# Staged queries, keys and values: two stores per unit, and another placing of attention's half steps

## The diff under test

The staging place keeps its 1024 columns, but queries lie in it as four tiles of (high, low) and values of the last two heads as eight blocks of (high, low), where each half had 512 columns of its own. The store of a unit of queries or keys is two transfers instead of four, of such a unit of values two instead of eight. QS holds for each row of a head dimension both halves beside each other. The reload of queries is still two transfers of 64 rows, and the scores read the tile in the new order. The string of half steps differs in most of its rows.

```diff
+        def stage_q(s):
+            q4 = stage_parts(s).rearrange("p (q a t) -> p q a t", q=4, a=2)
+            return q4[:, :, 0, :], q4[:, :, 1, :]
+        def stage_v(s):
+            m8 = stage_parts(s).rearrange("p (m a e) -> p m a e", m=8, a=2)
+            return m8[:, :, 0, :], m8[:, :, 1, :]
...
 HALF_STEPS = (
-    "0000000000000000000000000000000000000000000000001200110120000010020002001100100000000200000100101210"
-    "2111110120002110000114030100012000012120011002101211120000010010020100101011010100116002111110102001"
+    "0000000000000000000000000000000000000000000000000100101020001000200100011022000000200020000002100110"
+    "2121100001030020104000410001010000102020112011021211110010101011121011000200400300001000011000010000"
...
-                qq = queries(q).rearrange("p (a r t) -> p a r t", a=2, r=2)
+                qq = queries(q).rearrange("p (r a t) -> p a r t", a=2, r=2)
...
-                for a, src in enumerate(stage(s)):
-                    for r in range(2):
-                        rows = src[64 * r:64 * r + 64, :].bitcast(F32)
-                        if kind == "q":
-                            act.dma_start(QS[ft, 4 * c:4 * c + 4, :, a, r, :].rearrange("q d t -> d q t"),
-                                          rows.rearrange("d (q t) -> d q t", q=4))
-                        else:
-                            act.dma_start(KS[ft, c, 64 * a:64 * a + 64, r, :], rows)
+                for r in range(2):
+                    rows = stage_parts(s)[64 * r:64 * r + 64, :].bitcast(F32)
+                    if kind == "q":
+                        act.dma_start(QS[ft, 4 * c:4 * c + 4, :, r, :].rearrange("q d x -> d q x"),
+                                      rows.rearrange("d (q x) -> d q x", q=4))
+                    else:
+                        act.dma_start(KS[ft, c, :, r, :].rearrange("(a d) t -> d a t", a=2),
+                                      rows.rearrange("d (a t) -> d a t", a=2))
...
-                for a, src in enumerate(stage(s)):
-                    for f in range(2):
-                        view = src.rearrange("p (u n) -> p u n", u=2)[:, :, 128 * f:128 * f + 128]
-                        for i in range(2):
-                            act.dma_start(by_head[:, 2 * g + i, :, a, :],
-                                          view[:, i, :].rearrange("p (r e) -> p r e", r=2).bitcast(F32))
+                view = stage_parts(s).rearrange("p (i f x) -> p i f x", i=2, f=2).bitcast(F32)
+                for f in range(2):
+                    act.dma_start(VS[f, c, :, 2 * g:2 * g + 2, :, :].rearrange("p i a e -> p i (a e)"),
+                                  view[:, :, f, :])
...
-                                 QS[j, 4 * c + qt, :, :, :, :].rearrange("d a r t -> d (a r t)"))
+                                 QS[j, 4 * c + qt, :, :, :].rearrange("d r x -> d (r x)"))
```

More of the change, by code:

```diff
@@ L220 @@
 HALF_STEPS = (
-    "0000000000000000000000000000000000000000000000001200110120000010020002001100100000000200000100101210"
-    "2111110120002110000114030100012000012120011002101211120000010010020100101011010100116002111110102001"
-    "0000000001000020100000001000101222100200001000001000010021001220221011000000001000101000015202001000"
-    "0001121103001641202000000030001000101000010001110001010021101201110000010110010000021100000100010020"
-    "0031121021100110100020000000000101100000100101022130421211100011101020110000100000000000001001000011"
@@ L226 @@
-    "0000010100200010103000000000022011102100000010202120000110000001000000000010111001000001100010010000"
-    "1101101000000001002000101001010000010002000003120111001221110011202022000011504100001010100000011000"
+    "0000000000000000000000000000000000000000000000000100101020001000200100011022000000200020000002100110"
+    "2121100001030020104000410001010000102020112011021211110010101011121011000200400300001000011000010000"
+    "0010122001002100000000020000101222100200010000000010000021101220221012000100001000000110112200000010"
@@ L228 @@
+    "1000222100301560310000003000000000020001001001011010010021101201110000010110010000021100000100010020"
+    "0031121021100110101010000000000200100010000100302112222110201100020121110000100000000000010001000011"
+    "0000100100010112001010000000021012111100010000202120000020001101000000000001001010100300000100000000"
+    "2100200010000000200100000100001000010002000003120111001221110011202022000011504100001010100000011000"
     "1011102000101001000000000011002000100011001120010000112020100101001000100001000102001002000212011102"
-    "0021212001000100101010001011011000200100110012201210111200000100101000200110100300100002010022011000"
@@ L230 @@
-    "0010200121001010000000200000001000100011000000020100101110001000010000200100001000000020030000010000"
-    "0000000000202100000100001101011021010000220020010000100020100200010100010002000200101200002100010200"
+    "0021212001000100101010001011011000200100110012201210111200001001002000100100101001000000421010021022"
+    "0100002100010100000001100000001001000011000201000002111000001000000000200100001000011120021000000000"
+    "1000000100000101010002000010001020020000220020010000100020100200010100010002000200101200002100010200"
@@ L232 @@
     "0101200021002000010020200211000100002111110002002200200110000000200210000001100010000101011211302400"
-    "1000000001010011101000011000110100100311201031210000000001010001000100101000100000001001011101002000"
-    "0010100000020101000010000102212102121110020000000000000000000000000000100000000200020100200030101122"
-    "000010011110100000010010021012010000000010011000110210101101200012000310100010003015"
+    "1000000001010011101000011000000203101101130000201001000100110010020010000000100210001100100200000201"
@@ L236 @@
+    "0000000000003000001000010011112122211110011000000000000000000000000001000000000200020100200030101122"
+    "000010011110100010000001201010201000000010011001110101200101020102201001010010002115"
 )
@@ L1439, in stage, with stage_parts @@
             return STG[:, 1024 * s:1024 * s + 512], STG[:, 1024 * s + 512:1024 * s + 1024]
+        def stage_parts(s):
+            return STG[:, 1024 * s:1024 * s + 1024]
+        def stage_q(s):
[4 more added lines that the diff above has]
+            return m8[:, :, 0, :], m8[:, :, 1, :]
         def keys_of(kb):
@@ L1822, in store_qk @@
                     on.wait_ge(*e)
-                act.activation(stage(s)[0], PS[b][:, :], ACT.Identity,
-                               scale=0.125 if kind == "q" else 1.0).then_inc(*inc("qkv_hi", ("qh", u)))
+                if kind == "q":
+                    act.activation(stage_q(s)[0], PS[b][:, :].rearrange("p (q t) -> p q t", q=4), ACT.Identity,
+                                   scale=0.125).then_inc(*inc("qkv_hi", ("qh", u)))
+                else:
+                    act.activation(stage(s)[0], PS[b][:, :], ACT.Identity).then_inc(*inc("qkv_hi", ("qh", u)))
             def store_v(c, u, b, s, sbefore, ft, g):
@@ L1829, in store_v @@
                     on.wait_ge(*e)
-                to = stage(s)[0] if ft == 4 else stage(s)[0].bitcast(F32)
-                act.activation(to, PS[b][:, :], ACT.Copy).then_inc(*inc("qkv_hi", ("qh", u)))
+                if ft == 4:
+                    act.activation(stage_v(s)[0], PS[b][:, :].rearrange("p (m e) -> p m e", m=8), ACT.Copy).then_inc(
+                        *inc("qkv_hi", ("qh", u)))
+                else:
+                    act.activation(stage(s)[0].bitcast(F32), PS[b][:, :], ACT.Copy).then_inc(*inc("qkv_hi", ("qh", u)))
             def put_u(c, u, s, f):
@@ L1839, in put_qk @@
                 on.wait_ge("ql", u)
-                for a, src in enumerate(stage(s)):
-                    for r in range(2):
-                        rows = src[64 * r:64 * r + 64, :].bitcast(F32)
-                        if kind == "q":
-                            act.dma_start(QS[ft, 4 * c:4 * c + 4, :, a, r, :].rearrange("q d t -> d q t"),
-                                          rows.rearrange("d (q t) -> d q t", q=4)).then_inc(*landed(f"s_st{s}", ("qst", u)))
-                        else:
-                            act.dma_start(KS[ft, c, 64 * a:64 * a + 64, r, :], rows).then_inc(*landed(f"s_st{s}", ("qst", u)))
+                for r in range(2):
+                    rows = stage_parts(s)[64 * r:64 * r + 64, :].bitcast(F32)
+                    if kind == "q":
+                        act.dma_start(QS[ft, 4 * c:4 * c + 4, :, r, :].rearrange("q d x -> d q x"),
+                                      rows.rearrange("d (q x) -> d q x", q=4)).then_inc(*landed(f"s_st{s}", ("qst", u)))
+                    else:
+                        act.dma_start(KS[ft, c, :, r, :].rearrange("(a d) t -> d a t", a=2),
+                                      rows.rearrange("d (a t) -> d a t", a=2)).then_inc(*landed(f"s_st{s}", ("qst", u)))
             def put_v(c, u, s, ft, g):
@@ L1855, in put_v @@
                 on.wait_ge("ql", u)
```

(30 more changed lines are left out.)

## The computation

```python
def first_block(x, ...):
    h = rmsnorm(x, norm1_g)
    p = einsum('bsd,de->bse', h, w_in)
    u, dq, dk, dv, sq, sk, sv = ...            # columns of p
    a_out = pool_mixer(u, pool_w, pool_scale)
    b_out = diff_attention(dq, dk, dv, ...)    # 4 heads, two softmaxes each, values 128 wide
    c_out = stick_breaking_attention(sq, sk, sv, sb_norm_g)   # 4 heads of 64, run here as 2 pairs
    x = x + einsum('bse,ed->bsd', concatenate([a_out, b_out, c_out]), w_out)
    h2 = rmsnorm(x, norm2_g)
    x = x + einsum(silu(h2 @ w_gate) * (h2 @ w_up), w_down)
    return rmsnorm(x, final_norm_g)

s = einsum('bqhrd,bkhrd->bhrqk', q, k) * 64 ** -0.5           # scores, causal
```

## Baseline

| What | Value |
|---|---|
| median of 3 runs | 3701.42 us |
| the profiled execution | 3704.28 us |
| its span | 3702.5 us |
| TensorE matmuls busy | 3589.6 us (97%) |
| VectorE busy | 1913.0 us (52%) |
| ScalarE busy | 1663.8 us (45%) |
| granted TensorE clock, mean | 0.987 |
| DMA, mean | 206 GB/s |

### Its profile

One profiled execution on the slowest core, in us unless ns is written; L12 is line 12 of the kernel. 1 busy time (PEld: TensorE's weight loads), 2 busy tenths in 40 slices (PEclk: granted clock), 3 DMA queues, 4 the chain that ended last, 5 costly groups with the idle time before them and its releaser, 6 DMA issues.

```text
span 3702.5 us, 50185 instructions
## 1 busy us (share of the span) xinstructions
PE 3589.6 (97%) x18900; PEld 3064.6 (83%) x18900; DVE 1913.0 (52%) x4043; ACT 1663.8 (45%) x3393; POOL 804.4 (22%) x704
## 2 busy tenths in 40 slices
PE   7899999899999999999999999999999999999999
PEld 6788888787887888888888898888888888888788
DVE  4255654666657755445646555435478752111443
ACT  4344545445665554545544444435455542111322
POOL 3344343444454332000011001110000000000100
PEclk9999999999999999999999999999999999999999
DMA  6787677778776768555555556454454465555454
GB/s 188 219 252 223 192 219 259 267 273 291 253 266 224 242 216 298 179 172 190 176 173 177 172 211 214 160 198 165 165 213 147 148 231 183 191 182 205 172 191 155
DMA packets 328579, 763.90 MB, mean 206 GB/s; under 512 B 53393, under 2 KB 204945, under 8 KB 272018
## 3 DMA queue, kind: packets, MB, share of 16 engines
q1 hardware_dynamic: 267538, 725.02, 56.5%
q10 hardware_dynamic: 60800, 35.67, 3.5%
HBM read 586.25 MB, written 174.35 MB: 205 GB/s over the span
## 4 chain that ended last, share of the span: by engine, by line
PE 84%; DVE 6%; ACT 3%; DMA 3%; issue 1%; POOL 1%; ACTq 1%; SPq 1%; DVEq 0%
PE PS L1503 23%; PE PS L1505 23%; PE PS L1504 23%; PE PS L1622 3%; PE PS L1632 3%; PE PS L1614 2%; PE PS L1613 2%; PE PS L1646 2%; DMA XS<-in_w_ada 1%; POOL WF L2529 1%; ACTq L1861 1%; PE PS L1581 1%; DMA GROW<-in_gmlp_ln_g 1%; DVE BIG L2109 1%; ACT WF L1749 0%
## 5 line engine op out<-in xcount | busy, mean ns | idle before, releaser
L1503 PE MATMUL PS<-BIG,WF 128*128 128x512 f32 (+1 forms) x1792 | 687.4, 384 | 11.5 <-ACT BIG L1815 4.6
L1505 PE MATMUL PS<-BIG,WF 128*128 128x512 f32 (+1 forms) x1792 | 675.9, 377 | 0.0
L1504 PE MATMUL PS<-BIG,WF 128*128 128x512 f32 (+1 forms) x1792 | 675.7, 377 | 0.0
L2529 POOL TENSOR_TENSOR WF<-RAW,WF 128x512 fp32r<-128x512 f32 x380 | 507.5, 1360 | 631.1 <-ACT WF L1749 631.0
L1503 PE MATMUL PS<-WF,BIG 128*128 128x512 f32 (+1 forms) x1656 | 608.3, 367 | 7.6 <-DVE BIG L2098 4.6
L1505 PE MATMUL PS<-WF,BIG 128*128 128x512 f32 (+1 forms) x1656 | 592.4, 358 | 0.0
L1504 PE MATMUL PS<-WF,BIG 128*128 128x512 f32 (+1 forms) x1656 | 591.6, 357 | 0.0
L1503 PEld LDWEIGHTS PS<-BIG,WF 128*128 128x128 f32 x1792 | 342.5, 191 | 71.5 <-ACT BIG L1815 6.0
L1505 PEld LDWEIGHTS PS<-BIG,WF 128*128 128x128 f32 x1792 | 341.8, 191 | 63.0
L1504 PEld LDWEIGHTS PS<-BIG,WF 128*128 128x128 f32 x1792 | 342.6, 191 | 58.0
L1869 ACT ACTIVATE PP<-PS,SM 128x512 f32<-128x512 f32 (+3 forms) x320 | 198.9, 623 | 375.1 <-DVE SM L2194 364.2
(11 more groups left out here) (233 smaller groups left out, 6244.5 us busy)
## 6 DMA issues: line engine op xcount, KB each, us to landing
WF<-scratch_WS SPq DMA_DIRECT2D x264, 1024.0 KB, 5.0
scratch_WS<-WF SPq DMA_DIRECT2D x110, 1024.0 KB, 6.7
W<-scratch_WS SPq DMA_DIRECT2D x66, 1024.0 KB, 5.0
RAW<-in_w_in SPq DMA_DIRECT2D x84, 512.0 KB, 4.4
KV<-scratch_KS SPq DMA_DIRECT2D x60, 512.0 KB, 6.0
QQ<-scratch_QS SPq DMA_DIRECT2D x192, 128.0 KB, 5.3
XH<-in_x SPq DMA_DIRECT2D x32, 512.0 KB, 7.3
scratch_QS<-STG ACTq DMA_DIRECT2D x96, 128.0 KB, 4.0
```

The costliest lines, as they stand in the source:

```text
L1503: pe.matmul(o, Ah, Bh, start=first, stop=False)
L1504: pe.matmul(o, Ah, Bl, start=False, stop=False)
L1505: return pe.matmul(o, Al, Bh, start=False, stop=last)
L2529: pool.tensor_tensor(lo, rawp(n)[:, 512 * i:512 * i + 512], hi.bitcast(F32), ALU.subtract).then_inc(*inc("w_lo", ("w_lo", n, i)))
```

## Timing with the edit

The kernel now needs 1.1% less time.

The kernel after takes 3663.39 us, the median of 4 runs, against 3702.4 us for the kernel before beside it: ratio 0.9894 (95% interval 0.9882 to 0.9907), 39 us faster. The forecast was 3686 us with a range from 3668 us: the direction held, the gain is over twice the 16 us of the sum.

A forecast was written before the change was run, and what follows sets the result against it. TensorE was taken to bound the kernel, matmuls busy 3589.6 of 3702.5 us; 10 us at chunk 0, about 3 at 570 us and 2 or 3 for new places gave 15 to 16 us, so 3686 us, range 3668 to 3702.

The forecast's parts named there:

- the 16 us of the sum: Whole kernel: 9.6 us of waits and 5 us of clock at chunk 0, 10 expected back; about 3 at 570 us; 2 or 3 for places.
- TensorE's waits in the first 600 us set the price: Only TensorE's waiting or low clock can be won: about 113 us idle, 49.3 in the first 600 us, where the stores lie.
- 85 us less of issues: ScalarE's store issues: 48 at 642 ns, 48 at 619 ns and 48 at 503 ns go, most of it not on the path.
- the first chunk's end is what counts: End of chunk 0's projections: 9.6 us of TensorE's waits and 5 us of clock, of which 10 were expected back.
- 3 on the last chunk: At 570 us: about 3 us back from part of a 4.4 us wait and the low clock behind it.
- the value stores at chunk 0 take twice their usual time, 12 of them 13.27 us: End of chunk 0's projections: 12 value stores hold ScalarE for 13.27 us, 1.1 us each, about twice the median.
- 10 us back at chunk 0: End of chunk 0's projections: of 9.6 us of waits and 5 us of clock, 10 us expected back.
- a wait costs the clock behind it as well: Chunk 0, from the gap to 176 us: clock 0.67, so a third of 14.98 us busy, about 5 us.
- the wait for reloaded queries at 151 us: End of chunk 0's projections: TensorE waits 5.0 us for reloaded queries while value stores hold ScalarE; counted among the waits to win.
- 2 or 3 us for the new places: Moved half steps: 2 or 3 us, as they may fill some of the other 64 us of TensorE's idling.
- The rival that they open new waits that outweigh the gain: Chunks 1 to 3: new places open waits of scores or weights, giving 3712 us; chance of slower 0.12.
- Strided reads and writes at no cost: Staged halves: their strided reads and writes were forecast to cost nothing.

## Review

### Why the prediction was right in its direction and wrong in its size

**The main cause.** The kernel got 39 us faster (ratio 0.9894), some 28 us of it by the new stores (0.9924 with them alone) and the rest with the new places of half steps. The stores help because ScalarE, which comes to its next instruction only when its issues are through, is no longer held by those of the value stores at the end of each chunk's input projections (at the first chunk 15.41 us before, 3.06 us after). With the kernel after left as it is, but ScalarE held there by some 6.7 us of tiny copies per chunk and no transfer added, 22 us were lost (ratio 0.9954); with the eight value stores of a unit put back, in the longer pieces, as much (0.9953). TensorE had the same waits in both, 17.0 and 17.4 us for the low half that VectorE writes into BIG (the tile of the next chunk's input) after ScalarE's high half. What ScalarE has behind the stores is just what TensorE needs next: the high halves of the next chunk's input, the copies that weights are split from, the softmax probabilities.

**That TensorE's waits in the first 600 us set the price: right for most of it.** At its 3000th matmul, behind the last value store, the kernel after is 32 us ahead (584.9 against 617.0 us), of 41 us in the end.

**That 85 us less of issues are mostly off the path: right.** No gain from the two thirds of them that belong to queries and keys could be told from noise: the values' two stores alone gave a ratio of 0.9932, all the new stores 0.9924, both with the old places and an interval of 0.0019 to either side. Those stores are spread over the projections; the 16 issues of value stores come bunched at the end of each chunk's projections.

**That the first chunk's end is what counts: wrong, and this is the step that failed.** The sum put 10 us on chunk 0, 3 on the last chunk and nothing on the two between, without a reason. In 40 us around the value stores, TensorE's loss to waiting and to the low clock fell from 15.4 to 2.8 us at chunk 0, from 6.4 to 0.9 at chunk 1, from 9.0 to 1.7 at chunk 2 and from 7.6 to 0.9 at chunk 3: 12.6, 5.5, 7.3 and 6.7 us, 32 in all, where the sum had 13. The trace of before had them: stretches of 4 to 5 us of issues of value stores at 287, 424 and 564 us, and behind each a wait of TensorE, of 3.9 to 4.8 us, for a result of ScalarE or VectorE. With eight value stores of a unit put back into the kernel after, the loss rose by 5.6, 9.5, 5.8 and 9.1 us at the four chunks: by itself the first one's end is no dearer than the others.

**That the value stores at chunk 0 take twice their usual time, 12 of them 13.27 us: read from a part of the burst, and much of its length hung on the places.** All 16 stood in a row for 15.41 us. With the same old stores and only the new places the 16 took 8.51 us, so nearly half of that length came with the old places.

**10 us back at chunk 0: near the 12.6 measured, but in part by luck.** The new stores alone took the loss there from 15.4 to 7.7 us; the remaining 5 us came with the new places, which the sum had elsewhere.

**That a wait costs the clock behind it as well, 5 us at chunk 0: right, but counted for chunk 0 and in part for the last one only.** The granted clock of those four stretches was 0.83, 0.96, 0.91 and 0.91 before and 1.00 in each after. Right behind the 5.0 us wait of before, between 156 and 160 us, it was 0.50, the lower of TensorE's two levels, 1.2 instead of 2.4 GHz. Over the whole run matmuls were busy 21 us less for the same 18,900 instructions.

**That the wait for reloaded queries at 151 us hangs on the stores: wrong.** It is 5.0 us before, still 4.5 us with the new stores and the old places, and 5.4 us with the values' new stores alone. It is gone with the new places, under either kind of store: the first half step of attention then stands one piece of projection work later, and the reload has landed by the time that TensorE comes to it.

**2 or 3 us for the new places: too small.** Alone they gave 8 us (0.9978, interval 0.9968 to 0.9989), on top of the new stores about 11 us (0.9894 against 0.9924, from runs beside the same kernel before). The rival that they open new waits that outweigh the gain came true in part only with the old stores, where 17.0 us of waiting for BIG stood behind the bursts in place of the wait for queries.

**Strided reads and writes at no cost: held.** ScalarE's writes of the staged halves have a median of 598 ns after, 597 and 598 before, VectorE's 688 to 691 ns after, 678 to 691 before.

**One issue against sixteen.** "DMA: Bandwidth & Descriptors" of the Trainium skill, in its section "Issuing engines are not separate DMA queues", says that initiating transfers on several engines saves only the sequencer's time, "which is usually small relative to the DMA itself". By the trace this is so for one issue, 488 ns at the median against 5.4 us to landing for the value stores after. It does not carry over to sixteen in a row on an engine whose next result is waited for: with the eight value stores of a unit put back they held ScalarE for 7.61 us at chunk 0, and over the four chunks the run lost 22 us. The same page of the Trainium skill, under "Rules for kernel authors", advises to coalesce small transfers into a large one. The measured gain agrees, but here through the issuing engine: cutting the longer pieces into the old number of transfers lost 23 us.

**Still open.** Some 9 of the 41 us between the spans were won behind the last value stores, between TensorE's 3000th and 5000th matmul (617 to 1039 us in the kernel before). They go with the new places: over the same matmuls the kernel with the old stores and the new places gained 7 us on the kernel before, the one with the new stores and the old places lost 2 us. Which of the moved half steps brought them was not separated. Whether the longer pieces give the last 8 us between the old stores and the cut new ones is not settled, as the intervals touch.

### What to carry to other kernels

Price an issue on a compute engine by what stands behind it in that engine's program, not by its share of the span: here bunched issues ahead of a result that TensorE needed cost nearly their whole length (22 us for 27 us of holding ScalarE), spread ones nothing that could be told from noise. When such a burst recurs with each chunk, price every recurrence from its own stretch of the trace, clock included. A wait at the same moment as the suspect need not be its doing; see whether what ended it was issued by the same engine. And read a burst in a window that holds all of it.

### What the runs showed of the hardware

The time that ScalarE spends on an issue hardly depends on its bytes: 503 ns at the median for 64 KB and 488 ns for 256 KB of values. In a burst it can take much longer: four issues of 1.85 to 2.06 us started between 154 and 161 us before, with the DMA engines' share, as the profile counts it, at 1.07 to 1.09 between 151 and 164 us. But one of 2.20 us started at 282.5 us with eight value stores of a unit put back, where the share was 0.41 (282 to 285 us), so a high share was not needed for it.

The same 16 value stores took 15.41 us at the end of chunk 0 with the old places, with SyncE's reloads for attention issued beside them, and 8.51 us with the new places, with the reloads behind them. That the reloads made the difference is read from the two traces and was not tested. Cut into 32 rows each, in the longer pieces and with the new places, 16 took 7.61 us.
